# A chunked delta-rule recurrence: state products on one head's 64 rows and columns, ordered by head

### What is the reference?

```python
def step(S, inp):
    r_t, w_t, k_t, v_t, a_t, b_t = inp
    sa = jnp.einsum('bhij,bhj->bhi', S, a_t)
    S = S * w_t[:, :, None, :] + sa[..., None] * b_t[:, :, None, :] + v_t[..., None] * k_t[:, :, None, :]
    return S, jnp.einsum('bhij,bhj->bhi', S, r_t)

S_T, o = lax.scan(step, S0.astype(f32), (tm(rh), tm(wh), tm(kh), tm(vh), tm(a_vec), tm(b_vec)))
```

### What does the change do?

In the right side, a state product takes the head's own 64 partitions of `ar` and `st` instead of all 128. In the step, one state product for each head pair (128 columns of `st`) becomes one for each head, on 64 rows and 64 columns, and each is followed at once by the `gm` product that accumulates on it. Nothing else is changed.

```diff
 for m, q in PAIRS:
     hd = 2 * m + q // HD
-    mm(s.psum(0)[q:q + C, m, :], s.ar[k % 2][:, m, 0:C], st[:, m, q:q + HD], start=True, stop=False)
+    mm(s.psum(0)[q:q + C, m, :], s.ar[k % 2][q:q + HD, m, 0:C], st[q:q + HD, m, q:q + HD], start=True, stop=False)
     last = mm(s.psum(0)[q:q + C, m, :], s.gm[:, hd, 0:C], s.sav[:, hd * HD:(hd + 1) * HD],
               start=False, stop=True)
 last.then_inc(s.f_done, 1)
...
-for m in range(NT):
-    mm(s.psum(0)[:, m, :], st[:, m, :], s.ar[k % 2][:, m, C:P], start=True, stop=False)
-    for hd in (2 * m, 2 * m + 1):
-        q = hd % 2 * HD
-        last = mm(s.psum(0)[q:q + HD, m, :], s.sav[:, hd * HD:(hd + 1) * HD], s.gm[:, hd, C:P],
-                  start=False, stop=True)
+for m, q in PAIRS:
+    hd = 2 * m + q // HD
+    mm(s.psum(0)[q:q + HD, m, :], st[q:q + HD, m, q:q + HD], s.ar[k % 2][q:q + HD, m, C:P], start=True, stop=False)
+    last = mm(s.psum(0)[q:q + HD, m, :], s.sav[:, hd * HD:(hd + 1) * HD], s.gm[:, hd, C:P],
+              start=False, stop=True)
 last.then_inc(s.step_done, 1)
```

### Where does the old version spend its time?

One profiled execution on the slowest core, in us unless ns is written; L12 is line 12 of the kernel. 1 busy time (PEld: TensorE's weight loads), 2 busy tenths in 40 slices (PEclk: granted clock), 3 DMA queues, 4 the chain that ended last, 5 costly groups with the idle time before them and its releaser, 6 DMA issues.

```text
span 3671.6 us, 66535 instructions
## 1 busy us (share of the span) xinstructions
PE 3509.2 (96%) x24958; PEld 3211.0 (87%) x24958; DVE 2895.3 (79%) x5791; ACT 1885.5 (51%) x3723; POOL 1121.2 (31%) x776
## 2 busy tenths in 40 slices
PE   7989999999999999999998899999999999999997
PEld 7868899899999888888897788999999997888886
DVE  6865558888888899999678656598888888999885
ACT  4332323698989433333444223147989893333333
POOL 3300341233246333333232003412233563333331
PEclk9998899999999999999999879999999999999998
DMA  3200226779899999999221002367798999999972
GB/s 124 70 2 3 67 76 230 240 266 315 293 372 403 366 368 367 363 365 347 78 81 52 2 2 78 92 237 250 275 322 290 397 391 374 363 365 367 355 283 68
DMA packets 452318, 859.20 MB, mean 234 GB/s; under 512 B 35072, under 2 KB 261152, under 8 KB 450976
## 3 DMA queue, kind: packets, MB, share of 16 engines
q1 hardware_dynamic: 309376, 430.68, 33.7%
q0 software_dynamic: 92416, 336.17, 25.3%
q10 hardware_dynamic: 50208, 88.10, 6.4%
HBM read 763.92 MB, written 90.89 MB: 233 GB/s over the span
## 4 chain that ended last, share of the span: by engine, by line
PE 80%; DVE 10%; DMA 4%; ACT 2%; issue 2%; DVEq 1%; ACTq 0%; SPq 0%; POOL 0%
PE ps L1148 29%; PE ps L1077 12%; PE ps L744 11%; PE ps L1083 6%; PE ps L750 6%; PE ps L1115 4%; DMA m<-in_u,m 3%; DVE m L2162 2%; PE ps L879 2%; PE ps L765 2%; PE ps L889 1%; PE ps L892 1%; DMA m<-in_ut 1%; DVE m L2173 1%; PE ps L854 1%
## 5 line engine op out<-in xcount | busy, mean ns | idle before, releaser
L1148 PE MATMUL ps<-m,m 128*128 128x512 f32 x4608 | 1064.0, 393 | 7.8 <-DVE m L2224 7.8
L1148 PEld LDWEIGHTS ps<-m,m 128*128 128x128 f32 x4608 | 866.4, 188 | 205.2 <-issue 8.4
L1077 PE MATMUL ps<-m,m 128*128 128x384 f32 x4096 | 756.8, 336 | 0.4 <-ACT m L1449 0.4
L1077 PEld LDWEIGHTS ps<-m,m 128*128 128x128 f32 x4096 | 715.9, 189 | 1.5 <-issue 1.5
L706 POOL DMA_INDIRECT m<-in_u,m x320 | 453.2, 1416 | 835.5 <-DVE m L2173 688.0
L1553 ACT ACTIVATE m<-m 128x1024 fp32r<-128x1024 f32 x256 | 271.2, 1060 | 626.3 <-PE ps L1148 625.4
L706 POOL DMA_INDIRECT m<-in_v,m x320 | 366.0, 1144 | 705.5 <-DVE ps L2236 549.8
L744 PE MATMUL ps<-m,m 128*128 128x272 f32 x3648 | 476.0, 292 | 28.9 <-ACT m L1220 19.4
L744 PEld LDWEIGHTS ps<-m,m 128*128 128x128 f32 x3648 | 467.6, 191 | 32.3 <-issue 25.3
L1083 PE MATMUL ps<-m,m 128*128 128x384 f32 x2048 | 416.4, 344 | 20.1 <-DVE m L2162 20.0
L672 POOL TENSOR_TENSOR m<-m,m 128x1024 fp32r<-128x1024 f32 x108 | 273.4, 2535 | 515.4 <-ACT m L1220 515.3
(11 more groups left out here) (290 smaller groups left out, 4079.1 us busy)
## 6 DMA issues: line engine op xcount, KB each, us to landing
m<-in_ut SPq DMA_DIRECT2D x512, 256.0 KB, 5.2
m<-in_v SPq DMA_DIRECT2D x256, 512.0 KB, 6.6
expert_inputs<-m ACTq DMA_DIRECT2D x256, 192.0 KB, 4.9
m<-expert_inputs SPq DMA_DIRECT2D x256, 192.0 KB, 8.0
gate_matrix<-m ACTq DMA_DIRECT2D x64, 512.0 KB, 4.1
m<-gate_matrix SPq DMA_DIRECT2D x64, 512.0 KB, 6.2
m<-in_w_in SPq DMA_DIRECT2D x44, 512.0 KB, 3.8
m<-in_wq SPq DMA_DIRECT2D x32, 512.0 KB, 3.8
```

The lines of the kernel that those rows point to most:

```text
L1077: last = mm(ps[:, j, 0:DT], uh[j][:, k, :], x_[:, k, :], start=(k == 0 and x_ is xh), stop=False)
L1148: last = mm(ps[:, 2 * t + a, :], lhs[s][:, t * BLK:(t + 1) * BLK], rhs[s][:, a * 512:(a + 1) * 512], start=(n + w == 0), stop=(n == NK - 1 ...
```

### How long did it take before?

| what | before |
|---|---|
| median of 3 runs | 3663.66 us (3658.67 to 3666.49) |
| profiled execution's own time | 3673.36 us |
| its span | 3671.6 us |
| TensorE (PE) busy | 3509.2 us (96%) |
| weight loads (PEld) busy | 3211.0 us (87%) |
| VectorE (DVE) busy | 2895.3 us (79%) |
| ScalarE (ACT) busy | 1885.5 us (51%) |
| PE's share of the chain that ended last | 80% |

### Faster or slower?

The kernel now needs 3.4% more time.

The changed kernel takes 3789.72 us (median of 4 runs, 3782.82 to 3792.77) against 3665.07 us before (4 runs, 3658.67 to 3667.45): 124.7 us more, a ratio of 1.0337 with a 95% interval of 1.0322 to 1.0352. The forecast was slower, 3704 us with a range up to 3724 us; the sign came true and the time lies outside the range.

A forecast was written before the change was run, and what follows sets the result against it. TensorE was taken to bound the recurrence; right side and step together lose 1.6 to 2.8 us a chunk, 29 to 50 us over 18 chunks, taken as 40 us slower: 3704 us, range 3638 to 3724 us.

The forecast's parts named there:

- the sign: Whole kernel: slower by over 0.2%, chance 0.67; within 0.2% had 0.06, faster by over 0.2% had 0.27.
- half the rows buy little: Right side: its 32 instructions already issue in 1.13 us, about 0.031 us each, so halving rows alone gains little.
- the alternation as the cost: Right side and step: 64*64 state products alternate with 128*64 products; right side loses 1.5 to 2.1 us, step 0.1 to 0.7.
- the price of one change of shape: TensorE, right side and step: 0.10 to 0.14 us a change, two changes a head, estimated for the opposite direction.
- the 1.6 to 2.8 us of the prediction: Loss of right side and step together in one chunk, from eight heads costing 2.6 to 3.2 us in each.
- The sum: Recurrence: 18 chunks at 1.6 to 2.8 us make 29 to 50 us, taken as 40 us.
- The strongest way to the other side: Step: no stop between shapes on the same columns, 2.53 to 1.13 us, time 3638 us; chance of faster 0.27.

### Why the sign was right and the size was not

**The cause.** The change makes TensorE alternate, product by product, between tiles of 64 rows and tiles of 128 rows, and each change of shape makes it wait: 0.257 us pass from the start of one product to that of the next, in both directions, where a product of two instructions takes 0.058 us when the shape stays. That takes a right side from 1.13 to 4.06 us and a step from 2.52 to 4.11 us at full clock, 81 us in the 18 chunk turns. The rest of the 124.7 us goes with a lower granted clock in the two layers' recurrences, 0.75 and 0.74 against 0.84 and 0.81. That the alternation is the cause is shown from both sides. With the same products and shapes, but the state products first and the others after them, the kernel took 3604 us, 60 us less than before; with the order of the change and all products on 128 rows it took 3608 us; with all of them on 64 rows (half of each accumulated product left out) 3598 us. With the two products of a sum moved two heads apart and the alternation kept, it took 3728 us, and a product between two changes of shape still 0.26 us. So neither the sum that a product adds to nor the 64 rows nor the order by head is the cause.

The Trainium skill states the rule, in "TensorEngine Tiling (Array Packing)", section Key Properties: "Changing tiling mode (not just tile) drains the TensorE". The traces agree that every change of shape costs a wait: 0.257 us for a product between two changes of shape, 0.058 us for one among its own.

**What the prediction had right.** It said that TensorE, which works in program order, is the bound in the recurrence, so that a loss there is passed on nearly whole: at full clock a chunk's right side and step lost 4.52 us, and its whole turn grew by 4.40 us. It said that half the rows buy little: four instructions take 0.12 us on 64 rows as on 128. And it named the alternation as the cost, and slower as the likelier side.

**The step that failed: the price of one change of shape.** The prediction took 0.10 to 0.14 us. The upper figure comes from the right side of the kernel before, where the last group of four instructions, ahead of another shape, takes 0.26 us and the others 0.124 us on average; 0.10 us comes from no row. Measured, a change costs 0.257 - 0.058 = 0.20 us. Two things made the price too small.

First, time is lost behind a change as well as ahead of it, and the average hid that. The right side's first group starts at 280.72 us, behind 64*64 tiles, and takes 0.17 us up to the first of these rows (TensorE's timeline before: start us, us, engine, line, form, instructions), where each of the next six takes 0.117 us.

```profile
280.89 0.29 PE L905 MATMUL ps<-m,m 128*64 128x64 f32 x4
281.00 0.33 PE L904 MATMUL ps<-m,m 128*64 128x64 f32 x4
```

So 0.05 us are lost behind a change and 0.264 - 0.117 = 0.147 us ahead of one, 0.20 us together. The changed kernel has the same two parts: the first product of its right side, which follows tiles of its own shape, takes 0.21 us up to the next shape, and each later one, with a change on both sides, 0.257 us.

Second, in the step of the kernel before, the four instructions between two changes take 0.27 us (288.70 to 288.97 us), which seemed to bear the 0.14 us out. But there two heads share the wait. Taken one by one, these instructions start at 288.702, 288.709, 288.809 and 288.815 us, in pairs, and the next shape at 288.967 us. In the changed kernel the two instructions of a single head start at 323.630 and 323.737 us, and the next shape at 323.888 us: the same 0.107 us and 0.15 us, for half the work. Instead of the 1.6 to 2.8 us of the prediction a chunk lost 2.93 + 1.59 = 4.5 us at full clock.

**The step that was missing: the clock.** The sum was made from rows at full clock and put a change of the clock at nothing. The granted clock in the two layers' recurrences fell from 0.84 and 0.81 to 0.75 and 0.74. The two recurrences grew by 119.6 us, and 38 us of them go with the clock: 14 us in right sides and steps, 24 us in what the change doesn't touch. With 81 us for the changes of shape at full clock the two make up the loss. The clock follows the alternation run by run: over the whole program it was 0.954 to 0.957 in four runs of the changed kernel, 0.971 to 0.974 in seven runs of the kernel before, 0.966 and 0.971 in the two with the products of a sum moved apart, and 0.982 to 0.987 in the runs with the state products first or with one shape throughout. Why it falls with the alternation, no run shows.

**The strongest way to the other side**, that the two shapes follow each other without a stop, is refuted by the 0.257 us. Its sum holds where the stop is absent, but is too small: it took 1.4 us a chunk and gave 3638 us. With all products on 128 rows the step did fall by 1.44 us, and yet the kernel took 3608 us, with a clock of 0.94 in the recurrence.

### What carries over to other kernels?

Cutting a float32 product from 128 rows to 64 saved TensorE no time here, and it made the product a different shape from its neighbours. Where small products of two shapes add to the same sums, issue all of one shape and then all of the other, or give them one shape even at the price of multiplying zeros: 32 instructions took 1.1 to 1.2 us either way and 4.1 us when alternating. When a change of shape is priced from a trace, take the whole time of a group that stands between two changes, and see how much work shares it: here four instructions took 0.27 us between two changes, and two instructions 0.257 us.

### What did the runs show of the hardware that was not expected?

The granted clock fell while TensorE was recorded as busy. These rows give two windows of the changed kernel (window, its us, busy us of each engine with the instructions, granted clock, DMA):

```profile
280.00:283.60 3.60, 3.37 (x38) 2.63 (x38) 1.67 (x6) 0.56 (x2) 0.00 (x0) 1.00 0.02 5
283.60:287.00 3.40, 3.40 (x40) 2.80 (x40) 0.00 (x0) 0.38 (x1) 0.00 (x0) 0.55 0.00 0
```

In the first, most of it alternating products in a step, the clock is 1.00; in the second it is 0.55, with TensorE recorded busy for all 3.40 us. So being recorded as busy did not keep the clock up here. The waits at the changes of shape stand in the profile as busy time: a right side of the changed kernel at full clock is recorded busy for all of its 4.06 us, where the kernel before took 1.13 us for as many instructions. And the reverse: with the state products issued together, the clock stayed at 1.00 through the second layer's recurrence, although there was less work there. Of the 60 us that this order gained over the kernel before, only 24 us are shorter right sides and steps at full clock; that the rest is the clock is read from the granted clock, and no run held the clock and changed the order alone.
